# Norms by column chunks: the row scale moves from the norm's input to the results

## The chip, the cores and the metric

The kernel runs on one core of one Trainium2 chip. The metric is the device time of that core in microseconds. The five engines are named as the profile names them: PE (TensorE, matmuls; PEld its weight loads), DVE (VectorE), ACT (ScalarE), POOL (GpSimd) and SP (SyncE, which issues most DMAs). A change of 0.2% is 5 us here.

## The reference

256 tokens of width 2048 pass through one block and then two more layers. Every layer begins with the same norm, `x / sqrt(mean(x*x) + eps) * gain`, and its result is multiplied by a wide weight matrix:

```python
h = x
a = rms_norm(h, g_mix);  proj = a @ w_in;  h = h + attention(proj) @ w_out
m = rms_norm(h, g_moe);  h = h + hier_moe(m, ...)
n = rms_norm(h, g_ple);  h = h + sigmoid(n @ w_ple_gate) * (p @ w_ple)
x = rms_norm(h, g_final)                       # the first block's result
a = rms_norm_2(x, rec_norm);  rec = a @ rec_w_in
x = x + concat(rg_lru(rec), hgrn2(rec) * silu(rec)) @ rec_w_out      # recurrence
a = rms_norm_2(x, att_norm);  att = a @ att_w_in
x = x + diff_attention(att) @ att_w_out
```

In the recurrent layer `rg_lru` follows a causal convolution of four taps along the tokens, its output is multiplied by `silu` of another part of `rec`, and the second half (`hgrn2`) takes `q`, `f`, values and a gate from `rec`. In the last layer q and k pass a norm per head. The scale `1 / sqrt(mean + eps)` is one number per token, so `(x * scale * gain) @ w` equals `(x * gain) @ w * scale`.

## The kernel before

**Products.** All large products are exact to about fp32: each operand is split in a high and a low part, and three matmuls are summed. The activations lie in `x_hi`, `x_lo` (or `y_hi`, `y_lo`), 16 blocks of 128 channels by 256 tokens. A weight matrix is read in chunks of 512 columns (`W`), a chunk in 8 units of two 128-row blocks. A unit goes through a ring of four slots: SP issues its two DMAs into `raw` (`load_unit`), ACT copies it to `w_hi` (`high`, L255), DVE takes the difference into `w_lo` (`low`, L260), PE multiplies (`product`, L316). ACT's and DVE's step for unit j+4 stands in their order beside PE's unit j (`splits`), and it waits until PE has used unit j. Chunks take turns in two PSUM tiles, `out_ps`; a product may begin when the semaphore `out_free` says that the tile two chunks back was read. Where a product is wanted by channel, its result has channels on partitions and 256 tokens in a row; else it has tokens on partitions.

**Order.** The program of each engine is written by hand. Everything that is not a product stands in `hooks`, functions called ahead of a given unit of a given chunk, on each engine apart; nothing is moved by a scheduler. All engines run in order.

**The norms.** Before the first product (`mix`), after the gated product of the first block (`final`, then `rec`) and before the last layer (`att`) the norm is done at once: ACT squares tokens 0 to 127 (L366), DVE tokens 128 to 255 (L372), then root (L358) and reciprocal (L362), then both scale their rows into `xn` (L408, L415), and only then PE transposes `xn` in eight fills of four 128x128 blocks (`norm_fill`, L438) in the PSUM banks of `mix`; ACT writes `x_hi` out of them with the gain (L403), DVE `x_lo` (L425). In `rec` and `att` the last two fills stand at unit 1 of the product behind. The norms `moe` and `ple` are done another way ("late"): their fills are taken from `h` itself, chunk by chunk while the product ahead runs, and the scale is put on results later. `final` also rewrites all of `h` (L2302).

**The start.** SP issues x (two DMAs of 1 MB), the tables, eight vectors of 8 KB and two convolution arrays, and then the weights of `w_in`. POOL issues seven broadcast rows at the same time. PE first turns the vectors (L2076), which ACT copies to `cols`.

**Results.** ACT reads nearly all product results: the projections of the first layer (`proj_out`, L2174), `x_out` (L1161), Silu of the gate (L1200) and the gates' sigmoids (L1175) of `rg`, and `q_out`, `f_out`, `v_out`, `s_out` of the second half. In `rg` each of four groups has two products of 8 units and two short ones of one unit (the gates); they take the two PSUM tiles in turn.

## Time and profile before

| | us |
|---|---|
| median of 3 runs | 2475.79 (2472.76 to 2476.28) |
| the profiled execution, device time | 2475.08 |
| its span, first to last instruction | 2473.3 |
| PE busy | 2365.2 (96%) |
| DVE busy | 1721.3 (70%) |
| ACT busy | 1430.0 (58%) |
| mean granted TensorE clock | 0.983 |

The span is 1.8 us shorter than the device time of the same execution; what lies outside it is not in the profile. A timeline row gives the start, the length, the engine, the line, the instruction with what it writes and reads, how many follow each other, and in brackets how long the engine stood idle ahead of it and who ended that. In a row of a stretch the busy time of each engine is followed by the granted clock, where 1.00 is 2.4 GHz and 0.50 is 1.2 GHz.

### The profile page before, as it was taken

The numbers are of one execution on the slowest core, as the hardware profiler recorded it, in microseconds if no ns is written. First come the engines' busy times: TensorE is split into PE (matmuls) and PEld (weight loads), VectorE is DVE, ScalarE is ACT, GpSimd is POOL, SyncE is SP. The second block draws the span as 40 slices with busy tenths as digits, with TensorE's granted clock in tenths as the row PEclk, the third lists the DMA queues.
The fourth block names the chain that finished last, engine by engine and source line by source line (L and its number), as shares of the span: only waits on it lengthen the run. The fifth ranks groups of instructions, "written<-read, shape, count | busy, mean of one in ns | idle before, by whom it ended". The sixth has DMA issues, their size and how long they took to land.

```text
span 2473.3 us, 40083 instructions
## 1 busy us (share of the span) xinstructions
PE 2365.2 (96%) x13278; PEld 2067.3 (84%) x13278; DVE 1721.3 (70%) x2265; ACT 1430.0 (58%) x1748; POOL 15.7 (1%) x26
## 2 busy tenths in 40 slices
PE   6999897999999999997999999999999989999999
PEld 6999786887888878786999898989888878888887
DVE  4566465888989889755777656776867566666654
ACT  4454343877868787754666545555554455565553
POOL 1000000000000000000000000000000000000000
PEclk9999898999999999998999999999999999999999
DMA  5544453999989999663556655444454545555555
GB/s 167 162 132 145 135 181 120 335 349 312 376 299 374 329 341 368 213 194 112 174 169 189 205 189 169 151 154 151 146 162 145 180 144 187 178 168 180 169 179 163
DMA packets 278458, 506.48 MB, mean 205 GB/s; under 512 B 30929, under 2 KB 37345, under 8 KB 277825
## 3 DMA queue, kind: packets, MB, share of 16 engines
q1 hardware_dynamic: 276960, 499.66, 61.4%
q0 software_dynamic: 1376, 5.24, 0.8%
q8 instruction: 72, 1.18, 0.2%
q14 instruction: 50, 0.40, 0.0%
HBM read 502.55 MB, written 2.10 MB: 204 GB/s over the span
## 4 chain that ended last, share of the span: by engine, by line
PE 87%; DVE 4%; ACT 4%; issue 2%; DVEq 1%; DMA 1%; ACTq 1%; SPq 0%; POOL 0%
PE out_ps L316 77%; PE mix L1376 2%; PE mix L947 2%; ACT w_hi L255 1%; DVE w_lo L260 1%; PE mix L438 1%; PE mix L551 1%; PE mix L979 0%; PE out_ps L2095 0%; DVEq L1525 0%; DVE x_lo L425 0%; ACTq L1441 0%; PE mix L560 0%; SPq L1995 0%; PE mix L1005 0%
## 5 line engine op out<-in xcount | busy, mean ns | idle before, releaser
L260 DVE TENSOR_TENSOR w_lo<-raw,w_hi 128x1024 fp32r<-128x1024 f32 x756 | 918.1, 1224 | 588.5 <-ACT w_hi L255 565.5
L255 ACT ACTIVATE w_hi<-raw 128x1024 fp32r<-128x1024 f32 x756 | 799.5, 1059 | 769.7 <-PE out_ps L316 735.0
L316 PE MATMUL out_ps<-w_hi,x_hi 128*128 128x512 f32 x1728 | 684.9, 396 | 1.6 <-DVE x_lo L958 1.6
L316 PE MATMUL out_ps<-w_hi,x_lo 128*128 128x512 f32 x1728 | 674.4, 390 | 0.0
L316 PE MATMUL out_ps<-w_lo,x_hi 128*128 128x512 f32 x1728 | 673.6, 390 | 0.0
L316 PE MATMUL out_ps<-x_hi,w_hi 128*128 128x256 f32 x1408 | 405.2, 288 | 5.7 <-DVE w_lo L260 3.7
L316 PE MATMUL out_ps<-x_lo,w_hi 128*128 128x256 f32 x1408 | 400.1, 284 | 0.0
L316 PE MATMUL out_ps<-x_hi,w_lo 128*128 128x256 f32 x1408 | 400.1, 284 | 0.0
L316 PEld LDWEIGHTS out_ps<-w_hi,x_lo 128*128 128x128 f32 x1728 | 324.7, 188 | 68.8
L316 PEld LDWEIGHTS out_ps<-w_hi,x_hi 128*128 128x128 f32 x1728 | 325.2, 188 | 65.7 <-issue 1.8
L316 PEld LDWEIGHTS out_ps<-w_lo,x_hi 128*128 128x128 f32 x1728 | 325.2, 188 | 63.9
L316 PEld LDWEIGHTS out_ps<-x_hi,w_hi 128*128 128x128 f32 x1408 | 272.1, 193 | 8.3 <-issue 6.8
L316 PEld LDWEIGHTS out_ps<-x_lo,w_hi 128*128 128x128 f32 x1408 | 272.0, 193 | 0.2
L316 PEld LDWEIGHTS out_ps<-x_hi,w_lo 128*128 128x128 f32 x1408 | 271.8, 193 | 0.0
L260 DVE TENSOR_TENSOR w_lo<-work,w_hi 128x1024 fp32r<-128x1024 f32 x192 | 226.7, 1222 | 45.0 <-ACT w_hi L255 39.2
L255 ACT ACTIVATE w_hi<-work 128x1024 fp32r<-128x1024 f32 x192 | 200.9, 1059 | 66.4 <-PE out_ps L316 66.3
L316 PE MATMUL out_ps<-w_hi,y_hi 128*128 128x512 f32 x528 | 208.7, 395 | 1.6 <-DVE y_lo L660 0.9
L316 PE MATMUL out_ps<-w_hi,y_lo 128*128 128x512 f32 x528 | 206.6, 391 | 0.0
L316 PE MATMUL out_ps<-w_lo,y_hi 128*128 128x512 f32 x528 | 206.5, 391 | 0.0
L316 PEld LDWEIGHTS out_ps<-w_hi,y_hi 128*128 128x128 f32 x528 | 99.8, 189 | 22.5 <-DVE y_lo L660 1.3
L316 PEld LDWEIGHTS out_ps<-w_hi,y_lo 128*128 128x128 f32 x528 | 99.7, 189 | 20.9
L316 PEld LDWEIGHTS out_ps<-w_lo,y_hi 128*128 128x128 f32 x528 | 99.9, 189 | 20.2
(366 smaller groups left out, 1915.4 us busy)
## 6 DMA issues: line engine op xcount, KB each, us to landing
raw<-rec_w_in SPq DMA_DIRECT2D x384, 256.0 KB, 2.9
raw<-att_w_in SPq DMA_DIRECT2D x256, 256.0 KB, 2.9
raw<-w_in SPq DMA_DIRECT2D x128, 256.0 KB, 2.9
raw<-w_gate SPq DMA_DIRECT2D x128, 256.0 KB, 4.4
raw<-w_up SPq DMA_DIRECT2D x128, 256.0 KB, 4.9
work<-w_gate SPq DMA_DIRECT2D x128, 256.0 KB, 4.1
work<-w_up SPq DMA_DIRECT2D x128, 256.0 KB, 4.7
raw<-w_down SPq DMA_DIRECT2D x128, 256.0 KB, 4.4
```

The costliest lines, as they stand in the source:

```text
L255: act.activation(w_hi[:, slot], raw_at(rslot), ACT.Copy).then_inc(high_ready, 1)
L260: dve.tensor_tensor(w_lo[:, slot], raw_at(fl.raw_slot(j)), w_hi[:, slot], ALU.subtract).then_inc(low_ready, 1)
L316: mm = pe.matmul(o, lhs, rhs, start=first and q == 0, stop=k == last and q == 2, skip_group_check=by_channel)
L438: i = pe.transpose(nm.bank(f, kk * T + t * P, P), (h if nm.late else xn)[:, t, k * P:k * P + P], ident)
L551: pe.matmul(bank(n % 2, 0, T), q[lo:hi, P:T], k[lo:hi, :], start=True, stop=True)
L947: m = pe.matmul(bank(2 + b % 2, dd * P, P), xn[:, t, k * P:k * P + P], select_f[:, t, :], start=t == 0, stop=t == 1)
L1376: m = pe.matmul(bank(2 * (l % 2) + q // 4, (q % 4) * P, P), kk[:, n, t * P:t * P + P], qq[:, n, t * P:t * P + P], start=True, stop=True)
```

## The change

All norms now take the way of `moe` and `ple`: PE turns columns of `h` as they come, without the scale. `Norm` names for each chunk what it waits for. The scale of a token is put on what the product gives. Where the result has tokens on partitions, ACT's copy takes it as its scale, in two instructions of 512 columns for one of 1024 (`by_token_out`, `values_out`). Where it has channels on partitions, the scale is needed as a row: DVE writes two diagonals (`spread_scale`), PE multiplies ones with them (`spread_pe`), DVE keeps the row (`keep_token_scale`) and multiplies results with it (`times_token_scale`). These results were read by ACT before and are read by DVE now: seven chunks of the first layer (`keys_out`), x and s of each group of `rg` (`x_scaled`, `s_scaled`), q and f of each group of the second half (`q_scaled`, `f_scaled`). The two Silus behind them stay on ACT and work in place on what DVE wrote.

`final` leaves its scale out of `h` as well: `final_rows` multiplies `h` with the gain only, `late_var` puts the kept scale (twice) into the sum of squares of `rec`, and `add_to_h` multiplies with it when the recurrent result is added. `ple` writes its parts to `y`, so that `rec` can write `x` while that product runs.

At the start SP issues one gain vector, the identity, and then x by chunks of 512 columns between the first weights. The other vectors and tables stand behind, and POOL's rows wait for the last chunk of x.

```diff
+        def late_squares(act, nm, c, read=None):
             act.drain()
-            act.wait_ge(h_chunk, nm.chunks + c + 1)
+            act.wait_ge(*nm.ready[c])
             for t in range(NT):
-                act.activation(wk(nm.squares + t * W, W), h[:, t, c * W:(c + 1) * W], ACT.Square,
-                               accum_out=chunk_sq[:, t, c:c + 1])
+                m = act.activation(wk(nm.squares + t * W, W), h[:, t, c * W:(c + 1) * W], ACT.Square,
+                                   accum_out=nm.sums[:, t, c:c + 1])
...
-        def late_var(dve, nm):
+        def late_var(dve, nm, before=None):
+
             dve.wait_ge(norm_s["sums"], nm.n + 1)
-            dve.tensor_reduce(sum_sq, chunk_sq, AX.X, ALU.add)
+            dve.tensor_reduce(sum_sq, nm.sums, AX.X, ALU.add)
             dve.drain()
+            for _ in range(2 if before is not None else 0):
+                dve.tensor_tensor(sum_sq, sum_sq, before, ALU.mult)
+                dve.drain()
             dve.tensor_scalar(var, sum_sq, 1.0 / D, EPS, ALU.mult, ALU.add).then_inc(norm_s["var"], 1)
...
+        def spread_scale(dve, diag):
+
+            dve.drain()
+            for t in range(NT):
+                m = dve.tensor_scalar(wk(diag + t * P, P), ident, scale[:, t:t + 1], None, ALU.mult)
+            m.then_inc(norm_s["spread"], 1)
+
+        def spread_pe(pe, diag, n):
+            pe.wait_ge(norm_s["spread"], n + 1)
+            for t in range(NT):
+                m = pe.matmul(bank(3, T + t * P, P), kept("ones"), wk(diag + t * P, P), start=True, stop=True)
+            m.then_inc(norm_s["by_token"], 1)
+
+        def keep_token_scale(dve, n):
+            dve.wait_ge(norm_s["by_token"], n + 1)
+            dve.tensor_copy(token_scale[:], bank(3, T, T))
+            dve.drain()
+
+        def times_token_scale(dve, out, ps):
+            return dve.tensor_tensor(out, ps, token_scale[:].unsqueeze(1).to_broadcast([P, 4, T]), ALU.mult)
...
-            if nm.late:
-                pe.wait_ge(h_chunk, nm.chunks + f // 2 + 1)
+            pe.wait_ge(*nm.ready[f // 2])
...
-                    i = pe.transpose(nm.bank(f, kk * T + t * P, P), (h if nm.late else xn)[:, t, k * P:k * P + P], ident)
+                    i = pe.transpose(nm.bank(f, kk * T + t * P, P), h[:, t, k * P:k * P + P], ident)
...
+        def by_chunk(part, eng, nm):
+            return lambda c: (part(eng, nm, 2 * c), part(eng, nm, 2 * c + 1))
+
+        def fill_hooks(pe, nm, fills):
+
+
+            def at_unit(j):
+                if j in fills:
+                    by_chunk(norm_fill, pe, nm)(fills[j])
+                pe.wait_ge(norm_s["low"], nm.turns + j + 1)
+
+            return {j: lambda j=j: at_unit(j) for j in range(UNITS)}
...
+            if kept_scale is None:
+                dve.tensor_tensor(hs, ps[:], hs, ALU.add).then_inc(out_free, 1)
+            else:
+                for t in range(NT):
+                    m = dve.scalar_tensor_tensor(hs[:, t, :], hs[:, t, :], kept_scale[:, t:t + 1], ps[:, t, :], ALU.mult,
+                                                 ALU.add)
+                m.then_inc(out_free, 1)
...
-        def act_rg(act, fl):
-            def x_out(g):
-                chunk_done(act, fl)
-                act.activation(rg_x[:, :, PAD:PAD + T], by_channel(fl), ACT.Copy).then_inc(out_free, 1)
-                act.drain().then_inc(rg["x"], 1)
-
+        def act_rg(act, fl, head):
...
-                splits(high, act, fl, hooks=recurrence(g - 1) if g else None)
-                splits(high, act, fl, hooks={0: lambda: x_out(g), 4: lambda: conv_high(g)})
-                chunk_done(act, fl)
-                act.activation(rg_s, by_channel(fl), ACT.Silu).then_inc(out_free, 1)
+                splits(high, act, fl, hooks=recurrence(g - 1) if g else head)
+                splits(high, act, fl, hooks={4: lambda: conv_high(g)})
+                act.wait_ge(rg["s"], g + 1)
+                act.activation(rg_s, rg_s, ACT.Silu).then_inc(rg["silu"], 1)
...
+            def x_scaled(g):
+                chunk_done(dve, fl)
+                if g == 0:
+                    keep_token_scale(dve, 1)
+                times_token_scale(dve, rg_x[:, :, PAD:PAD + T], by_channel(fl)).then_inc(out_free, 1)
+
+            def s_scaled(g):
+                chunk_done(dve, fl)
+                times_token_scale(dve, rg_s, by_channel(fl)).then_inc(out_free, 1)
+                dve.drain().then_inc(rg["s"], 1)
...
-                splits(low, dve, fl, hooks=recurrence(g - 1) if g else None)
-                splits(low, dve, fl, hooks={1: lambda: conv(g), 5: lambda: conv_low(g)})
-                splits(low, dve, fl, units=1)
+                splits(low, dve, fl, hooks=recurrence(g - 1) if g else head)
+                splits(low, dve, fl, hooks={0: lambda: x_scaled(g), 1: lambda: conv(g), 5: lambda: conv_low(g)})
+                splits(low, dve, fl, units=1, hooks={0: lambda: s_scaled(g)})
...
+            def q_silu(g):
+                act.wait_ge(hg["q"], g + 1)
+                act.activation(hq, hq, ACT.Silu)
+                act.drain().then_inc(hg["qsilu"], 1)
...
+            def q_scaled():
+                chunk_done(dve, fl)
+                times_token_scale(dve, hq, by_channel(fl)).then_inc(out_free, 1)
+                dve.drain().then_inc(hg["q"], 1)
+
+            def f_scaled(g):
+                chunk_done(dve, fl)
+                times_token_scale(dve, hf, by_channel(fl)).then_inc(out_free, 1)
...
+            head = {3: lambda: (late_var(dve, nm), by_chunk(norm_low, dve, nm)(CHUNKS - 1)), 4: lam_sums,
+                    5: lambda: norm_scale(dve, nm), 7: lam_out}
...
+            def vec(i, n):
+                return sp.dma_start(vec_rows[16 * i:16 * i + 16, 0, :], d[n].rearrange("a (k p) -> (a k) p", p=P))
+
+            vec(0, "g_mix").then_inc(gain_loads, 16)
+            sp.dma_start(ident, d["tables"][:, 0:P]).then_inc(gain_loads, 16)
+            w = d["w_in"][0]
+
+            def first_unit(j):
+                load_unit(sp, fl, j, [w[(UNIT_K * j + r) * P:(UNIT_K * j + r + 1) * P, W_IN[0][1] * W:(W_IN[0][1] + 1) * W]
+                                      for r in range(UNIT_K)])
+
+            x_cols = d["x"][0].rearrange("(t p) n -> p t n", p=P)
+            for c, units in enumerate(((0, 1), (2, 3), (), ())):
+                sp.dma_start(h[:, :, c * W:(c + 1) * W], x_cols[:, :, c * W:(c + 1) * W]).then_inc(x_chunk[c], 16)
+                for j in units:
+                    first_unit(j)
+            sp.dma_start(keep[:, P:], d["tables"][:, P:keep_n]).then_inc(start_loads, 16)
+            for i, n in enumerate(vec_names[1:], 1):
+                vec(i, n).then_inc(start_loads, 16)
...
-            pe.wait_ge(start_loads, 16 * 11)
-            pe.transpose(bank(3, 0, P), vec_rows[:, 0, :], ident)
-            pe.transpose(bank(3, P, 80), vec_rows[0:80, 1, :], ident[0:80, 0:80]).then_inc(vecs_turned, 1)
-            pe.wait_ge(vecs_ready, 1)
-            norm_pe(pe, norms["mix"])
-            def keys_and_values():
+            pe.wait_ge(gain_loads, 32)
+            pe.transpose(bank(3, 0, 16), vec_rows[0:16, 0, :], ident[0:16, 0:16]).then_inc(gain_turned, 1)
+            mixn = norms["mix"]
+            by_chunk(norm_fill, pe, mixn)(0)
...
+                    keys_and_values({0: lambda: (pe.wait_ge(vecs_ready, 1), spread_pe(pe, MIX_DIAG, 0))})
...
+                    if n == 0:
+                        hooks = joined(hooks, fill_hooks(pe, mixn, {1: 1, 3: 2, 5: 3}), {6: turn_vecs})
+                    product(pe, fl, x_parts, by_channel=name[0] != "v", hooks=hooks)
...
+                product(pe, fl, y_parts, hooks={5: lambda: by_chunk(norm_fill, pe, rec)(c - 1)} if c else {
...
-            norm_pe(pe, norms["rec"], fills=FIRST_FILLS)
...
+            turned = by_chunk(norm_fill, pe, norms["att"])
+            paired_pe(pe, fl, pe_hg(pe, fl), late={2: {2: lambda: turned(0), 5: lambda: turned(1)}, 3: {2: lambda: turned(2)}})
...
+            act.wait_ge(gain_turned, 1)
+            act.activation(cols[:, 0:KD], bank(3, 0, KD), ACT.Copy)
+            act.drain().then_inc(gain_ready, 1)
+            mix_high = by_chunk(norm_high, act, mixn)
+            for f in range(2):
+                norm_high(act, mixn, f)
+                high(act, fl, f)
+            high(act, fl, 2)
+            norm_high(act, mixn, 2)
+            high(act, fl, 3)
+            norm_high(act, mixn, 3)
...
+                splits(high, act, fl, hooks={0: lambda: sig_out(c - 1), 2: lambda: late_squares(act, final, c - 1, gated_squared),
+                                             4: lambda: late_squares(act, rec, c - 1), 6: lambda: turned(c - 1)} if c else
...
+            head = {0: lambda: sig_out(CHUNKS - 1), 1: lambda: late_squares(act, final, CHUNKS - 1, gated_squared),
+                    2: lambda: late_squares(act, rec, CHUNKS - 1), 3: lambda: (norm_root(act, final), turned(CHUNKS - 1)),
+                    4: lambda: norm_root(act, rec)}
...
+            def keys_out(name):
+                chunk_done(dve, fl)
+                ps = chunk_ps(fl)
+                if name == "kvb":
+                    for g in range(2):
+                        half = slice(g * B_DIM, (g + 1) * B_DIM)
+                        dve.tensor_tensor(kb[half, g, :], ps[half, 0, 0:T], token_scale[half, :], ALU.mult)
+                    for t in range(NT):
+                        dve.tensor_scalar(vb[:, t, :], ps[:, 1, t * P:t * P + P], scale[:, t:t + 1], None, ALU.mult)
+                    dve.drain().then_inc(p1_keys, 1)
+                else:
+                    half = int(name[-1])
+                    at_, n = {"qa": (qk, 0), "ka": (qk, A_HEADS), "qb": (qb, 0)}[name[:2]]
+                    times_token_scale(dve, at_[:, n + 4 * half:n + 4 * half + 4, :], by_channel(fl)).then_inc(p1_keys, 1)
+                dve.drain().then_inc(out_free, 1)
...
+            def final_rows(c):
+
+                dve.wait_ge(gated_squared, c + 1)
+                dve.wait_ge(ple_loads, 16)
+                at_ = slice(c * W, (c + 1) * W)
+                dve.tensor_tensor(h[:, :, at_], h[:, :, at_],
+                                  final_gain[:, at_].unsqueeze(1).to_broadcast([P, NT, W]), ALU.mult)
+                dve.drain().then_inc(h_chunk, 1)
...
+                splits(low, dve, fl, hooks={1: lambda: gate_out(c - 1), 3: lambda: final_rows(c - 1),
+                                            6: lambda: turned(c - 1)} if c else
...
-            gate_out(D // W - 1)
-            norm_stats_dve(dve, norms["final"])
-            dve.wait_ge(norm_s["scale"], norms["final"].n + 1)
-            dve.wait_ge(ple_loads, 16)
-            for t in range(NT):
-                dve.scalar_tensor_tensor(h[:, t, :], h[:, t, :], scale[:, t:t + 1], final_gain, ALU.mult, ALU.mult)
-            norm_dve(dve, norms["rec"])
-            head = dve_rg(dve, fl)
+            head = {0: lambda: gate_out(CHUNKS - 1), 1: lambda: final_rows(CHUNKS - 1), 2: lambda: late_var(dve, final),
+                    3: lambda: (norm_scale(dve, final), dve.drain(), late_var(dve, rec, first_scale), turned(CHUNKS - 1)),
+                    5: lambda: (norm_scale(dve, rec), dve.drain(),
+                                dve.tensor_tensor(scale, scale, first_scale, ALU.mult), spread_scale(dve, REC_DIAG))}
```

Two places where the rows of an engine's order move. SP at the start of the program, where `raw` is the first weights and `keep` the tables, before:

```order
L1992 DMA h<-x 128x2048 x2
L1993 DMA keep<-tables 128x608
L1995 DMA work<-g_mix 16x128
...
L1999 DMA work<-rg_conv_b 16x128
L234 DMA raw<-w_in 128x512 x16
L234 DMA raw<-w_in 128x256 x16
```

and in the changed kernel:

```order
L2048 DMA work<-g_mix 16x128
L2051 DMA keep<-tables 128x128
L2060 DMA h<-x 128x2x512
L239 DMA raw<-w_in 128x512 x4
L2060 DMA h<-x 128x2x512
L239 DMA raw<-w_in 128x512 x4
L2060 DMA h<-x 128x2x512 x2
L2063 DMA keep<-tables 128x480
...
L2068 DMA work<-rg_conv_b 16x128
L239 DMA raw<-w_in 128x512 x8
```

Four units of weights moved ahead of nine small arrays and most of the tables; the other four units of the first chunk stay behind them.

DVE in a group of `rg`, from the low part of the convolved x (`e_lo`) past the second product's end to the first step of the recurrence (`waits rg_gates`), before:

```order
L1258 TENSOR_TENSOR e_lo<-work,e_hi 128x1024 [waits rg_chigh]
L259 REGISTER_ALU
L260 TENSOR_TENSOR w_lo<-raw,w_hi 128x1024 [waits high_ready]
...
L1264 TENSOR_SCALAR work<-work,small 128x256 [waits rg_gates]
L1264 TENSOR_SCALAR work<-work,small 128x256 x3
```

and in the changed kernel:

```order
L1281 TENSOR_TENSOR e_lo<-work,e_hi 128x1024 [waits rg_chigh]
L264 REGISTER_ALU
L265 TENSOR_TENSOR w_lo<-raw,w_hi 128x1024 [waits high_ready]
...
L419 TENSOR_TENSOR work<-out_ps,token_scale 128x1024 [waits unit_used]
L264 REGISTER_ALU
L265 TENSOR_TENSOR w_lo<-raw,w_hi 128x1024 [waits high_ready]
...
L1287 TENSOR_SCALAR work<-work,small 128x256 [waits rg_gates]
L1287 TENSOR_SCALAR work<-work,small 128x256 x3
```

DVE has a new step here, the scaling of the gate's input (`s_scaled`), with three low parts of weights between it and `e_lo` and three between it and the recurrence. ACT's Silu, which waited for PE, waits for this step.

## Rows read from the trace of the kernel before

**Rows 1.** The page, the chain that ended last, by engine.

```profile
PE 87%; DVE 4%; ACT 4%; issue 2%; DVEq 1%; DMA 1%; ACTq 1%; SPq 0%; POOL 0%
```

**Rows 2.** Waits of PE over the whole span: us in total, times, longest.

```profile
PE mix L438 <- ACT work L408: 30.0, 3, 18.5
PE mix L2076 <- DMA work<-rg_conv_b: 15.4, 1, 15.4
...
PE out_ps L316 <- ACT work L1175: 2.8, 4, 0.7
...
PE mix L551 <- DMA work<-work: 1.7, 1, 1.7
```

**Rows 3.** Timeline 0 to 30 us: start us, us, engine line, what, [idle before].

```profile
0.74 0.88 SPq L1992 DMA_DIRECT2D h<-x  x2
...
11.32 0.91 SPq L234 DMA_DIRECT2D raw<-w_in  x2
...
18.57 6.38 PE L438 MATMUL mix<-keep,work 128*128 128x128 f32 x32 [2.59 <-ACT work L408]
...
19.70 6.56 ACT L403 ACTIVATE x_hi<-mix,cols 128x256 fp32r<-128x256 f32 x16 [1.22 <-PE mix L438]
```

**Rows 4.** DMA issues 0 to 70 us: count, KB each, us to landing.

```profile
h<-x SPq DMA_DIRECT2D x2, 1024.0 KB, 7.5
raw<-w_in SPq DMA_DIRECT2D x16, 128.0 KB, 2.2
```

**Rows 5.** Chain of waits (start us, us, what): the first product, and one later.

```profile
28.61 25.79 PE out_ps L316 x192
...
1154.03 43.21 PE out_ps L316 x360
```

**Rows 6.** Stretches (clock is third from last), and the transposes of one (ns min/median/max).

```profile
19.00:21.00 2.00, 2.00 (x12) 2.00 (x11) 0.34 (x1) 1.29 (x4) 1.63 (x2) 1.00 0.71 283
...
30.00:32.00 2.00, 2.00 (x12) 2.00 (x11) 1.87 (x2) 0.04 (x1) 0.00 (x0) 0.50 0.93 287
...
L438 PE MATMUL mix<-keep,work x6: 421/421/421, 19.0 to 20.1; 128*128 128x128 f32 x6
```

**Rows 7.** PE timeline behind the gated product, and transposes inside a later product.

```profile
1125.71 0.39 PE L316 MATMUL out_ps<-w_hi,x_lo 128*128 128x512 f32 x1
1144.64 5.38 PE L438 MATMUL mix<-keep,work 128*128 128x128 f32 x24 [18.55 <-ACT work L408]
1149.68 0.56 PE L316 MATMUL out_ps<-x_hi,w_hi 128*128 128x256 f32 x1
...
L438 PE MATMUL mix<-keep,work x8: 270/273/273, 1153.0 to 1153.8; 128*128 128x128 f32 x8
```

**Rows 8.** PE timeline ahead of the attention layer.

```profile
1991.97 5.28 PE L438 MATMUL mix<-keep,work 128*128 128x128 f32 x24 [8.85 <-ACT work L408]
1997.00 0.48 PE L316 MATMUL out_ps<-w_hi,x_hi 128*128 128x512 f32 x1
```

**Rows 9.** Chain of waits in the recurrence, first group, and DVE beside it.

```profile
1199.64 1.02 ACT work L1200
...
1204.61 46.34 PE out_ps L316 x384
...
1198.36 1.22 DVE L260 TENSOR_TENSOR w_lo<-raw,w_hi 128x1024 fp32r<-128x1024 f32 x1 [1.66 <-ACT w_hi L255]
```

**Rows 10.** Timeline of DVE and ACT in the recurrence, second group.

```profile
1288.74 5.17 DVE L1252 SCALAR_TENSOR_TENSOR work<-work,cols 128x256 f32<-128x256 f32 x12
1294.16 4.63 DVE L260 TENSOR_TENSOR w_lo<-raw,w_hi 128x1024 fp32r<-128x1024 f32 x4 [0.24 <-issue]
...
1302.74 1.06 ACT L255 ACTIVATE w_hi<-raw 128x1024 fp32r<-128x1024 f32 x1 [2.75 <-DMA raw<-rec_w_in]
```

**Rows 11.** Timeline of DVE: one 1024-column operation that reads PSUM.

```profile
1985.39 1.22 DVE L703 TENSOR_TENSOR h<-out_ps,h 128x1024 f32<-128x1024 f32 x1
```

**Rows 12.** Stretch of one group of the gated layer: PE, PEld, DVE, ACT.

```profile
1620.00:1730.00 110.00, 109.07 (x745) 100.74 (x745) 82.11 (x98) 59.47 (x59) 0.00 (x0) 1.00 0.48 153
```

372 lines of the change are left out of this document (189 added, 183 removed).

## The prediction

> **What bounds the kernel now.** Read first the chain that ended last [rows 1]: 87% of it is PE. So only time in which PE stands or works at less than its pace can be won, and an operation that ACT or DVE gains or loses counts only where PE waits for it. The waits of PE come next [rows 2]: the longest are 15.4 us for the last small vector at the start, and 30.0 us in three pieces, the longest 18.5, for ACT's rescaled rows (L408). The reader should see that these four waits are the norms that are done at once, and that everything else is pieces of some us. Then each of the three places in the timeline [rows 3, 7, 8], because the wait alone leaves out the transposes behind it. Last the places where the change gives DVE what ACT did [rows 9 to 12].
>
> **The start.** Before, the weights are issued behind x and twelve small arrays, from 10.9 us on (0.46 us an issue), PE transposes from 18.57 to 24.95, and the first product begins at 28.61 and ends at 54.40 [rows 3, 5]. A later product makes 360 such matmuls in 43.21 us, 0.12 each, so 24 of them, a unit, take 2.88 us, and the first 192 would take 23.0; they took 25.79, so 2.75 us went to the clock of 0.50 behind PE's idle time [rows 5, 6].
>
> After, the second DMA of unit 0 is the fifth that SP issues: 0.74 + 4 x 0.46 = 2.6 us. Its landing is not shown. Bounds from the rows: 2.2 us for 128 KB, 7.5 us for x with 2 MB and POOL's rows under way [rows 4]; I take 4.0, as 1.1 MB stand in front and POOL now waits. So it lands at 6.6 (4.8 to 10.1). ACT's high part takes 1.06 [rows 10], DVE has a fill's low part (about 0.82, as ACT's fill: 6.56 us for eight) and then the unit's (1.22) [rows 3, 9]: with some semaphores the first product begins at 10 (8 to 13). It then takes 23.0, the same 2.75 at the low clock, and three chunks of transposes inside it at 0.8 us for eight at full clock [rows 7], 2.4 in all. The ACT order there is dense (squares, high parts of fills and weights for units 4 to 7, whose DMAs are issued only behind the nine small ones, near 16 us): I add 1.2 us of waiting near unit 4. End: 10 + 29.4 = 39.4, against 54.40: -15.0. Ahead of the second chunk PE waits for the diagonals and multiplies ones with them, 1.0 us. Net -14.0; with the bounds above and up to 3 us of such waits -9 to -17.
>
> A weighing: all through the first fills the row shows a granted clock of 1.00, and yet the transposes take 421 ns each, where those inside a later product take 273 [rows 6, 7]. By the granted clock alone, the early product would begin at full pace and the 2.75 us would fall away. The Trainium skill (TensorE: Matmul & The Clock Gate, What's actually happening) says that the throttled state is the default and activity releases it; by that the early start pays as before, which is what the 421 ns say too. I go by the durations. The skill (DMA: Bandwidth & Descriptors, Anatomy of one DMA) puts a DMA at about 2.0 us plus bytes over 436 GB/s; as an estimate from that page, 1.1 MB would be in at 2.6 + 2.0 + 0.9 = 5.5 us at best with everything behind one another, and the sum would be a microsecond smaller.
>
> **Keys.** The first attention scores already wait 1.7 us for the doubled keys [rows 2]. ACT made them right behind a high part. DVE makes them behind its low part, 1.22 us later, and with one more small instruction: +1.5 us (0 to 2.5).
>
> **Final and rec.** The last matmul of the gated product starts at 1125.71 and the next product at 1149.68; less 0.25 for the matmul itself that is 23.7 us, and 0.8 for the eight transposes inside that product: 24.5 [rows 7]. After, all 32 transposes stand inside products, 3.2 us, and two matmuls with ones, 0.3. The cover must hold: for each chunk ACT's sigmoid, DVE's gate, ACT's squares and DVE's gain (1.22 each on DVE, 1.3 to 1.5 on ACT) follow one another, each behind one weight unit. I follow them at a pace of 2.7 us a unit: gate written 7.7 us into the chunk, squares 9.2, h ready 12.9, PE's fill due at 13.6. That holds by 0.7 us; each microsecond beyond would cost one, three times over. In the first product of the recurrence the last chunk is ready at 7.8, due at 8.6; its low parts at 15, due at 18; the diagonals at 18.6, due at 21. -21.0 (-18 to -22).
>
> **Att.** Idle 8.85, transposes from 1991.97 to 1997.00 at the low clock, 0.8 later: 14.7 [rows 8, 7]. After 3.2: -11.5 (-10 to -12). lam's small steps go behind weight units; nobody waits for them.
>
> **The recurrence, where the change speaks against itself.** In each group the second product's end starts a chain that PE waits for: high part, table load, Silu (1199.64 to 1200.66), high part, table load, sigmoids out of the first gate product, and only then is the PSUM tile free for the next x product, at 1204.61 [rows 9]; PE waits 0.7 us at L1175, four times [rows 2]. After, Silu waits for DVE: DVE's low part ends at 1198.36 + 1.22 = 1199.6, the scaling takes 1.22 [rows 11], with drain 1200.9, and Silu ends at 1201.95, not 1200.66. The table load is ahead of the wait and hidden. The tail behind is the same, so PE waits 1.3 us longer a group, 5.2 in four. In groups 2 to 4 DVE is already late: convolution to 1293.9, four low parts without a gap, and ACT waits 2.75 us for a DMA that was issued late for that [rows 10]; x's scaling adds 1.22 there, and about 0.5 of it reaches the end of the product: +1.5. Together +6.7. Bounds: 0 if the chain has room I don't see, 4 x (1.3 + 1.22) = 10.
>
> **Hidden.** q and f of the gated layer: DVE is busy 82.1 of 110 us in a group [rows 12], two more operations of 1.22 fit where it waits for ACT's high parts. Values and attention rows in two ACT instructions, the kept scale in h's additions: beside PE. Five further chunks of the first layer on DVE: beside PE. For all of these +0.9 (0 to 5, if each of some ten handovers shows half a microsecond).
>
> **Sum.** -14.0 + 1.5 - 21.0 - 11.5 + 6.7 + 0.9 = -37.4. Against the profiled execution's 2475.08: 2437.7. The runs' median is 0.7 above that execution: 2438.
>
> **Rivals.**
> 1. The scaling in the recurrence is hidden. For it: DVE stands idle 1.66 us ahead of that low part [rows 9]. Against it: that idle time lies ahead of the chunk's end. 2438 - 6.7 = 2431. Chance 0.13.
> 2. The start moves less: the loads of x and weights hinder each other and the nine small ones delay units 4 to 7, so that PE waits several times and stays at the low clock. For it: h<-x took 7.5 us [rows 4]. Against it: most of what was beside it is gone. With 8 us less: 2446. Chance 0.14.
> 3. DVE's new steps show in PE everywhere: 15 of them outside the recurrence (seven chunks of the first layer, eight of the gated one) at 1.22 us are 18 us: 2456 less the 2.4 already counted, 2454. For it: in the gated layer ACT and PE wait for DVE's levels. Against it: only pieces of a microsecond in rows 2. Chance 0.08.
> 4. Slower than before. All 23 results that DVE now reads stand at the head of its queue and wait for PE's last matmul of a chunk, with the low parts of the ring behind them. If PE runs its ring dry at each, it stands a high part and two DVE steps, 1.06 + 1.22 + 1.22 = 3.5 us [rows 10, 9, 11]: 23 x 3.5 = 80.5 against 46.5 won, 2475.1 - 46.5 + 80.5 = 2509. It decides from 46.5 / 23 = 2.0 us a handover on. Against it: the ring holds four units, 11.5 us of PE, and ACT did the same reads in the same places. Chance 0.03.
>
> **Chances.** Forecast 0.60, rivals 0.13, 0.14, 0.08 and 0.03, the rest 0.02 beyond. A measurement of this kernel tells from about 0.2%, 5 us. Faster 0.96, same 0.01, slower 0.03. Of the unknowns the start has the widest bounds (8 us), then the recurrence (10), the rest 5; the forecast's own range is 2430 to 2446. To hold 8 in 10 with rivals 1 and 2: 2427 to 2450.
>
> **What would show it.** First matmul of the first product near 10 us and the first at the second chunk near 40. No wait of PE for L408 or its like; the starts of the products on both sides of the old gaps within 1 us but for the eight transposes. The wait at the gates' sigmoids near 2.0 to 2.5 us instead of 0.7, with Silu released by DVE. The wait for the doubled keys near 3 us. I am wrong if PE's waits at the fills inside the gated product are above 1 us each, if the wait at the gates does not grow, or if the low clock lasts longer at the start than before.

## The result, and the profile after

The changed kernel takes 2458.98 us in the median of seven runs (2450.67 to 2463.64) against 2474.88 for the kernel before (2472.76 to 2476.28): ratio 0.9934, 95% interval 0.9925 to 0.9944. It is faster by 15.9 us, less than half of the 37.4 that were forecast, and lies above the range of 2427 to 2450. The profiled execution is one of its shorter ones: 2453.72 us, 21.4 less than the profiled execution before.

The spread is itself a result. The seven runs before the change lie within 3.5 us, the seven after it within 13, and they go with the clock: 2450.67 us at a mean granted clock of 0.987, 2463.64 at 0.980.

The page of the changed kernel, with the row that answers to [rows 1]:

```profile
span 2451.9 us, 40280 instructions
PE 2371.4 (97%) x13287; PEld 2069.4 (84%) x13287; DVE 1740.1 (71%) x2299; ACT 1429.8 (58%) x1819; POOL 15.8 (1%) x26
PE 85%; DVE 5%; ACT 4%; issue 2%; DVEq 2%; DMA 1%; ACTq 1%; SPq 0%; POOL 0%
```

Its waits of PE (us in total, times, longest), to be read beside [rows 2]:

```profile
PE out_ps L321 <- ACT work L1187: 7.4, 4, 1.8
...
PE mix L2148 <- DMA keep<-tables: 3.1, 1, 3.1
PE out_ps L321 <- DVE work L419: 3.0, 4, 0.8
PE mix L445 <- DMA h<-x: 3.0, 1, 3.0
...
PE mix L410 <- DVE work L404: 2.1, 1, 2.1
PE mix L561 <- DMA work<-work: 2.0, 1, 2.0
```

The 30.0 us for rescaled rows and the 15.4 for the last small vector are gone: what was to be removed was removed. In their place stand pieces. At the start there are 3.1 and 3.0 us for the first loads. The wait on the gates' sigmoids (L1187 now, L1175 before) has grown from 2.8 to 7.4 us, and one on the diagonals (L404) is new. The four waits on DVE's scaling (L419) are not new time: they stand where PE waited for ACT's Silu before the change, ahead of the first gate product, about as long:

```profile
PE out_ps L316 <- ACT work L1200: 2.7, 4, 0.7
```

Waits do not add up to the time, so the two executions are laid side by side at events that both have. The table gives when each event starts, and how far the changed kernel is ahead there:

| event | before | after | ahead | forecast |
|---|---|---|---|---|
| first matmul of the keys' product | 54.2 | 42.0 | 12.2 | 14.0 |
| first sum into `h` | 325.4 | 316.0 | 9.4 | 12.5 |
| third from last of the experts' sums into `h` | 1018.6 | 1011.2 | 7.4 | 12.5 |
| first table load for the gates' sigmoids, recurrence | 1201.6 | 1177.4 | 24.2 | 32.2 |
| first sum after the recurrence | 1406.4 | 1393.4 | 13.0 | 26.8 |
| second sum after the gated layer | 1941.9 | 1931.5 | 10.4 | 25.9 |
| first sum after the attention layer | 2422.1 | 2400.7 | 21.4 | 37.4 |
| end of the span | 2473.3 | 2451.9 | 21.4 | 37.4 |

The last column is the prediction's own sum up to there (the whole small term is booked in the gated layer, 1.3 of the 6.7 us ahead of the first sigmoids). At the last of the experts' sums, 1024.3 and 1018.1, the changed kernel is 6.2 us ahead; a fall of the clock at 1014 us stands between the two events. Between the recurrence's first sigmoids and the sum behind it 11.2 us are lost where 5.4 were forecast. The attention layer gives its 11.0 us as forecast (11.5). The rest goes in ones and threes, some of it where the change touched nothing.

### The profile page after: what moved, and what is told of

Read it like the earlier page. It is cut to its first block, busy times and chain, and to the rows that moved or that the text cites. A ratio compares the mean times of both kernels' runs of the same rounds, so it can differ in the third digit from the quotient of the medians.

```text
span 2451.9 us, 40280 instructions
## 1 busy us (share of the span) xinstructions
PE 2371.4 (97%) x13287; PEld 2069.4 (84%) x13287; DVE 1740.1 (71%) x2299; ACT 1429.8 (58%) x1819; POOL 15.8 (1%) x26
## 4 chain that ended last, share of the span: by engine, by line
PE 85%; DVE 5%; ACT 4%; issue 2%; DVEq 2%; DMA 1%; ACTq 1%; SPq 0%; POOL 0%
PE out_ps L321 75%; PE mix L1400 2%; DVE w_lo L265 2%; ACT w_hi L260 2%; PE mix L963 2%; PE mix L445 1%; PE mix L561 1%; PE mix L995 0%; DVE work L1275 0%; PE out_ps L2175 0%; DVEq L1557 0%; ACTq L1463 0%; PE mix L570 0%; PE mix L1707 0%; PE out_ps L2171 0%
## 5 line engine op out<-in xcount | busy, mean ns | idle before, releaser
L265 DVE TENSOR_TENSOR w_lo<-raw,w_hi 128x1024 fp32r<-128x1024 f32 x756 | 921.0, 1227 | 564.1 <-ACT w_hi L260 539.5
L321 PE MATMUL out_ps<-w_hi,x_hi 128*128 128x512 f32 x1616 | 643.3, 398 | 1.6 <-DVE x_lo L974 1.6
L321 PE MATMUL out_ps<-w_hi,x_lo 128*128 128x512 f32 x1616 | 632.1, 391 | 0.0
L321 PE MATMUL out_ps<-w_lo,x_hi 128*128 128x512 f32 x1616 | 631.4, 391 | 0.0
L321 PE MATMUL out_ps<-x_hi,w_hi 128*128 128x256 f32 x1408 | 406.8, 289 | 10.7 <-ACT work L1187 5.5
L321 PEld LDWEIGHTS out_ps<-w_hi,x_lo 128*128 128x128 f32 x1616 | 304.5, 188 | 64.9
L265 DVE TENSOR_TENSOR w_lo<-work,w_hi 128x1024 fp32r<-128x1024 f32 x192 | 226.7, 1222 | 46.3 <-ACT w_hi L260 40.3
L321 PE MATMUL out_ps<-w_hi,y_hi 128*128 128x512 f32 x640 | 252.8, 395 | 2.8 <-ACT work L1187 1.8
L321 PE MATMUL out_ps<-w_lo,y_hi 128*128 128x512 f32 x640 | 250.6, 392 | 0.0
L321 PE MATMUL out_ps<-w_hi,y_lo 128*128 128x512 f32 x640 | 250.6, 392 | 0.0
L321 PEld LDWEIGHTS out_ps<-w_hi,y_hi 128*128 128x128 f32 x640 | 121.2, 189 | 28.0 <-issue 2.0
L321 PEld LDWEIGHTS out_ps<-w_hi,y_lo 128*128 128x128 f32 x640 | 121.0, 189 | 25.5
L321 PEld LDWEIGHTS out_ps<-w_lo,y_hi 128*128 128x128 f32 x640 | 121.2, 189 | 24.5
```

The lines of the kernel that those rows point to most:

```text
L265: dve.tensor_tensor(w_lo[:, slot], raw_at(fl.raw_slot(j)), w_hi[:, slot], ALU.subtract).then_inc(low_ready, 1)
L321: mm = pe.matmul(o, lhs, rhs, start=first and q == 0, stop=k == last and q == 2, skip_group_check=by_channel)
```

## The first four runs: two suspects

**Suspect one, at the start.** In the changed kernel GpSimd's three clearings of memory wait for the turned vectors, and these are now turned at the seventh unit of the first product, not ahead of it. The timeline of DVE, POOL and PE in the changed kernel, from a time when PE is inside the first product (start us, us, engine line, what, [idle before]):

```profile
33.71 0.16 DVE L393 TENSOR_REDUCE norm_small<-norm_small 128x2 f32<-128x8 f32 x1
33.95 4.20 DVE L398 TENSOR_SCALAR norm_small<-norm_small 128x2 f32<-128x2 f32 x1
34.44 3.71 DVE L265 TENSOR_TENSOR w_lo<-raw,w_hi 128x1024 fp32r<-128x1024 f32 x1
...
34.29 1.83 POOL L2114 MEMSET e_hi<- 128x2048 f32 x1
36.04 1.83 POOL L2115 MEMSET e_lo<- 128x2048 f32 x1
37.79 0.34 POOL L2116 MEMSET select_t<- 128x256 f32 x1
...
41.39 1.00 PE L410 MATMUL mix<-work,keep 128*128 128x128 f32 x4 [2.13 <-DVE work L404]
```

Two numbers a partition should cost DVE 0.2 us, not 4.20; the instruction ends at 38.15, just behind the last clearing (38.13). It stands on the way to the first norm's scale and so to the diagonals, for which PE waits 2.13 us ahead of the keys' product. Before the change the same clearings ran from 16.8 to 20.6, when DVE waited for ACT anyway.

**Suspect two, in the recurrence.** The timeline of ACT and PE at the first group's gates:

```profile
1175.38 1.06 ACT L1212 ACTIVATE work<-work 128x1024 f32<-128x1024 f32 x1 [1.17 <-DVEq L1263]
1176.35 1.04 ACT L260 ACTIVATE w_hi<-raw 128x1024 fp32r<-128x1024 f32 x1
1177.41 1.28 ACT L1187 ACT_TABLE_LOAD   x1
1178.70 1.57 ACT L1187 ACTIVATE work<-out_ps,cols 128x256 f32<-128x256 f32 x4
...
1175.44 0.38 PE L321 MATMUL out_ps<-e_hi,w_hi 128*128 128x256 f32 x1 [0.74 <-DVE work L419]
1180.40 0.38 PE L321 MATMUL out_ps<-x_hi,w_hi 128*128 128x256 f32 x1 [1.83 <-ACT work L1187]
```

This is the chain of [rows 9] with DVE put into it: Silu (L1212) waits for the scaling, then high part, table load, sigmoids, and PE stands 1.83 us for a free tile where it stood 0.7. And behind this gap the granted clock falls from 1.00 to 0.50. Four 10 us stretches, each from about the gap on (clock third from last):

```profile
1180.00:1190.00 10.00, 9.60 (x67) 9.61 (x68) 5.07 (x8) 5.78 (x9) 0.00 (x0) 0.83 0.47 152
1235.00:1245.00 10.00, 8.17 (x69) 7.97 (x68) 5.09 (x8) 7.25 (x13) 0.00 (x0) 1.00 0.41 118
1290.00:1300.00 10.00, 8.16 (x56) 7.96 (x56) 2.97 (x3) 7.04 (x12) 0.00 (x0) 0.83 0.39 116
1350.00:1360.00 10.00, 8.82 (x32) 7.12 (x33) 4.25 (x7) 5.96 (x11) 1.07 (x2) 0.83 0.71 217
```

A mean of 0.83 over 10 us is 1.7 us lost at half clock. It happens behind three of the four gaps of 1.83 us, and behind none of the kernel before, where the gaps are 0.7. Theory: a gap of about 2 us is paid twice, once as a gap and, in some of the places, once more as a fall of the clock.

Four versions follow, the first of them the same: the changed kernel again, each suspect removed alone, both removed. The kernel before stood at 2474.8, 2475.5 and 2474.9 us beside the three groups of runs of this document, so medians of different groups can be compared to within about 1 us.

### The changed kernel again

> The changed kernel itself, run again to see what of its time repeats. Theory A (the gap of 1.84 us at the gates trips the half clock, and so do other gaps of 1.7 to 2.6 us, by where they happen to fall): the waits repeat to a tenth of a microsecond, the gap before the first gate product of each group in the recurrence is again 1.8 us, a fall of the granted clock follows it in two to four of the four groups, while the falls in unchanged stretches (870, 1014, 1837 in the profile at hand) come and go; median 2454 to 2462 us, ratio 0.993. Theory B (the changed kernel always takes the same time at each place, and the spread comes from elsewhere): falls at the same thirteen places as in the profile at hand.

2455.08 us (four runs, 2450.01 to 2461.03). The waits at the diagonals (2.13 us) and at the sigmoids (7.4 in four) are the same to a tenth of a microsecond; some others differ by up to 0.9, such as the one on the scaling in the last group, 1.29 us instead of 0.80. The falls differ more: behind the gates they come in two groups of four here, at 870 and 1014 us none comes, at 1842 one again. So theory B is out. What the expectation did not have is the place where the two executions differ most. Stretches of the changed kernel's first profile, then of this one (PE, PEld, DVE, ACT, POOL busy, clock, DMA share, GB/s):

```profile
40.00:45.00 5.00, 3.61 (x18) 3.64 (x19) 2.28 (x5) 0.76 (x1) 0.00 (x0) 0.66 0.41 123
45.00:60.00 15.00, 15.00 (x133) 15.00 (x133) 9.66 (x9) 7.43 (x7) 0.00 (x0) 1.00 0.59 178
```

```profile
40.00:45.00 5.00, 2.87 (x19) 2.81 (x18) 2.92 (x5) 1.43 (x3) 0.00 (x0) 0.83 0.47 138
45.00:60.00 15.00, 15.00 (x72) 15.00 (x72) 6.37 (x6) 4.24 (x4) 0.00 (x0) 0.50 0.36 111
60.00:78.00 18.00, 18.00 (x88) 18.00 (x88) 6.36 (x9) 4.24 (x4) 0.82 (x2) 0.51 0.45 141
```

The gap of 2.13 us is the same in both. Behind it the clock falls in both. In the first it comes back inside the keys' product, which takes 18.0 us (16.5 before the change). In the second PE never pauses and still works at 0.50 through nearly the whole product, which takes 30.4 us, and the clock comes back only in the next one: 133 and 72 matmuls in the same 15 us. At the first sum into `h` this execution is 2.1 us behind the kernel before, where the other is 9.4 ahead. That is the spread: of eleven runs of this kernel four lie between 2450.0 and 2453.7 and seven between 2458.3 and 2463.6. Only two of the eleven are profiled, one of each kind.

### Silu off the way

```
             splits(high, act, fl, hooks={4: lambda: conv_high(g)})
-            act.wait_ge(rg["s"], g + 1)
-            act.activation(rg_s, rg_s, ACT.Silu).then_inc(rg["silu"], 1)
             splits(high, act, fl, units=1)
+            act.wait_ge(rg["s"], g + 1)
             gates(g, 0)
...
-            recurrence = lambda g: {0: lambda: gates(g, 1), 2: lambda: rate_exp(g), 4: lambda: root(g),
+            def silu(g):
+                act.activation(rg_s, rg_s, ACT.Silu).then_inc(rg["silu"], 1)
+            recurrence = lambda g: {0: lambda: gates(g, 1), 1: lambda: silu(g), 2: lambda: rate_exp(g), 4: lambda: root(g),
```

> The gate's Silu is moved off ScalarE's way between the product and the gates' sigmoids: it now stands behind the second half of the sigmoids, at the next chunk's second unit. Theory A (the sigmoids come late because Silu waits for VectorE's scaling, and the 1.84 us gap this opens also lowers the clock): the four waits of 1.8 us at the gates fall to 0.7 or less, no fall of the clock stands behind them, a group's 53.2 to 54.7 us becomes 51.0 to 51.8, and the kernel gains 7 to 11 us on the changed kernel: median near 2449, ratio to the kernel before 0.989 to 0.990. Theory B (the price in the recurrence is VectorE's load, whatever ScalarE's order): the waits of 0.7 to 0.8 us on the scaling stay, and with them most of the loss; gain 0 to 4 us.

2451.04 us (2441.57 to 2452.41), by the medians 4.0 less than the changed kernel beside it. The wait on the sigmoids is 0.7 us in all instead of 7.4, and the stretch of the recurrence runs at full clock:

```profile
1160.00:1380.00 220.00, 212.04 (x1634) 204.78 (x1633) 167.14 (x205) 131.93 (x146) 1.07 (x2) 1.00 0.56 176
```

From the table load of one group's sigmoids to that of the next it takes 54.7 us, against 55.9 in the changed kernel where no fall comes and 57.4 where one does; in the kernel before it is 53.7. (The expectations count a group from other events, some 2.8 us shorter; the differences are the same within 0.2.) The median hides part of the gain, since three of the four runs here fall into the upper cluster of the changed kernel's times and only two of its own four beside them: upper against upper it is 2451.5 against 2460.3 in the mean, lower against lower 2441.6 against 2450.3, 8.8 and 8.7 us. That lies in theory A's 7 to 11, with four runs and a median that by itself would not say so. Not all comes back, 1.0 us a group is left, and part of theory B holds. It is not the 0.74 us on the scaling (L419): before the change PE waited 0.68 there for Silu. The wait that the kernel before does not have is the one on a late low half of DVE (L265) behind the convolution, 0.75 us in the changed kernel's second group and 1.19 here.

### Clearing early

```
+            pool.memset(e_hi[:].bitcast(F32), 0.0)
+            pool.memset(e_lo[:].bitcast(F32), 0.0)
+            pool.memset(select_t[:].bitcast(F32), 0.0)
+            pool.drain().then_inc(e_cleared, 1)
             pool.wait_ge(x_chunk[CHUNKS - 1], 16)
...
             pool.wait_ge(vecs_turned, 1)
             pool.dma_start(bias_tabs, d["tables"][:, a:a + 3 * SCORE]).then_inc(row_loads, 16)
-            pool.memset(e_hi[:].bitcast(F32), 0.0)
-            pool.memset(e_lo[:].bitcast(F32), 0.0)
-            pool.memset(select_t[:].bitcast(F32), 0.0)
-            pool.drain().then_inc(e_cleared, 1)
```

> GpSimd's three clearings of memory (4.0 us in all) stand at the head of its program, before VectorE has anything to do, where in the changed kernel they run at 34.3 to 38.1 us. Theory A (GpSimd's clearing holds VectorE up): VectorE's tensor_scalar of 128x2 takes 0.2 us instead of 4.20 and the low half beside it 1.2 instead of 3.71, the waits of 2.1 and 2.4 us before and in the keys' product shrink to under 1 us each, the fall of the clock behind them goes, the keys' product starts 1 to 2 us earlier and the kernel gains 2 to 5 us: median near 2455. Theory B (the long instruction is a wait that the record books as work): it stays at 4.20 us, gain under 0.5 us.

2447.27 us (2445.01 to 2449.56). DVE's instruction is short again, and the keys' product starts at 40.4 and takes 16.6 us at full clock. The timeline of DVE, the wait of PE, and a stretch:

```profile
34.34 0.17 DVE L398 TENSOR_SCALAR norm_small<-norm_small 128x2 f32<-128x2 f32 x1
34.84 1.23 DVE L265 TENSOR_TENSOR w_lo<-raw,w_hi 128x1024 fp32r<-128x1024 f32 x1 [0.33 <-ACT w_hi L260]
```

```profile
PE mix L410 <- DVE work L404: 0.3, 1, 0.3
```

```profile
40.00:58.00 18.00, 18.00 (x157) 18.00 (x158) 11.28 (x10) 9.09 (x9) 0.00 (x0) 1.00 0.63 192
```

So DVE was held up by GpSimd. The DMA that GpSimd issues ahead of the clearings stayed where it was, at 34.2 us, so it was the clearings. The gain was larger than expected, 7.8 us on the changed kernel beside it on the same chip and 11.7 on its eleven runs, since the expectation counted the gap and one short fall, not the long one. The second wait that it named, 2.4 us inside the keys' product, was a misreading: it stands ahead of the first product, at 10.7 us, and is 2.37 us here too.

The Trainium skill (SBUF — State Buffer, Who interferes with whom) says that a VectorE instruction in a two-port mode and a GpSimd instruction exclude each other for the whole instruction, and that whoever comes first wins. The trace agrees that it is a stop and not a slowdown, 4.20 us instead of 0.17; here DVE waited through all three clearings, which follow each other closely. Who came first the trace shows the other way round: the row of DVE's instruction starts at 33.95, that of the first clearing at 34.29, and still DVE waited. In which mode the instruction ran no row tells.

### Both

> Both edits together (Silu late, clearing early). If each works at its own place, the gains add: 9 to 15 us on the changed kernel, median near 2446, ratio to the kernel before about 0.988. If falls of the clock elsewhere make most of the difference between two versions, the sum differs from the two parts by up to 5 us, and the difference is in stretches whose code is the same.

2437.57 us (2435.41 to 2439.07); ratio to the kernel before 0.9848, interval 0.9832 to 0.9865. Against the changed kernel's 2458.98 that is 21.4 us, as much as the change gained in its profiled execution. The parts add: 7.8 by the medians and 8.7 by the clusters make 16.5, and the medians of the runs beside it give 17.5 (with 4.0, the medians' own difference for Silu, they would make only 11.8). This version beats both kernels. Run again, beside other versions:

> The version with both edits once more, beside the last one on the same chip: 2435 to 2439 us, as before, with falls of the clock at the doubled keys, in the attention and in the mixture's stretches, and none in the recurrence.

2437.04 us (2435.05 to 2441.82), ratio 0.9848 (0.9830 to 0.9866). Neither profile has a fall in the recurrence. The short ones elsewhere are at 66 and 721 us in the first and at 66, 571, 1012 and 1821 in the second, besides those in the first attention and ahead of the experts that every version has, the kernel before too.

## Testing the clock

### A gap by itself, ahead of the keys

Whether the gap lowers the clock, and not something that GpSimd does, can be tested with GpSimd out of the way. On the version with both edits DVE makes the diagonals three times more:

```
 def spread_scale(dve, diag):
     dve.drain()
+    for _ in range(3 if diag == MIX_DIAG else 0):
+        for t in range(NT):
+            dve.tensor_scalar(wk(diag + t * P, P), ident, scale[:, t:t + 1], None, ALU.mult)
+        dve.drain()
     for t in range(NT):
```

> The version with both edits (2437.6 us), in which VectorE makes the two diagonals ahead of the keys' product four times over, some 1.8 us more, so that TensorE waits there 2.1 us instead of 0.34; GpSimd clears early and holds nobody up. Theory A (the gap itself lowers the clock, and the low clock can last through the keys' product): a fall at 41 to 43 us in every run, and the times in two clusters, near 2441 where it is short and near 2450 where the keys' product takes 30 us instead of 16.6; median 2441 to 2450. Theory B (the long low clock of the changed kernel came of VectorE being held up by GpSimd, not of the gap): all runs within 2 us of 2439.5.

Six runs: 2439.82, 2440.73, 2450.04, 2453.28, 2453.94, 2454.15; median 2451.66. Two clusters, as theory A says: the lower one 2 to 3 us above the version without the gap, the upper one 12 to 17, in the mean 15. The profiled execution is of the upper one (2450.04): PE waits 2.03 us at the diagonals, and the keys' product takes 29.8 us.

```profile
45.00:60.00 15.00, 15.00 (x72) 15.00 (x72) 6.46 (x6) 4.23 (x4) 0.00 (x0) 0.50 0.37 114
60.00:75.00 15.00, 15.00 (x72) 15.00 (x72) 4.81 (x4) 4.23 (x4) 0.00 (x0) 0.50 0.46 141
```

The 1.7 us of added idle time cost 2 to 17. What decides between the short and the long fall is open: both have the same gap and the same work behind it. Four profiled executions have such a gap. In the one with the short fall the clock falls 0.2 us after PE's work begins again, in the three with the long one (the changed kernel's second, Silu off the way alone, and this one) 0.7 to 1.8 us after it; four are too few to make a cause of it.

### The size of the gap at the gates

On the version with the clearings early alone (2447.27 us). First half of DVE's scaling, which was the wrong lever; two of the four channel tiles stay without their scale, so the kernel leaves out a part of the layer:

```
-    times_token_scale(dve, rg_s, by_channel(fl)).then_inc(out_free, 1)
+    dve.tensor_tensor(rg_s[:, 0:2, :], by_channel(fl)[:, 0:2, :], ...).then_inc(out_free, 1)
```

> The version with the clearings early and Silu where the changed kernel has it (2447.3 us); VectorE scales only two of the four channel tiles of the gate's product (the two others are left as they stand in memory), so that the scaling takes 0.6 us instead of 1.22. Theory A (the gap also lowers the clock): the gaps of 1.84 us at the gates become 1.2 us, no fall of the clock stands behind them any more, and the gain is four times 0.6 us and the 4 to 6 us that the three or four falls cost: 6 to 8 us, median 2440 to 2441. Theory B (only the waits count, the falls would come anyway): 2.4 us or less, median 2445.

2444.04 us (2443.56 to 2445.71), 3.2 less; theory A missed. The gap did not become 1.2 us: PE still waits 1.84 on the sigmoids, and instead the wait on the scaling fell from 0.74 to 0.21 in three of the groups. PE's product and ACT's Silu are released by the same scaling, so its length moves both and leaves the distance between them. Two falls remain in the recurrence, behind two of the four gaps of 1.84, where the version it starts from has three. In the profiles these two make the recurrence 3.1 us shorter. That is no test of the theory, but it shows what the gap is made of: ACT's row behind the release.

Then half of Silu; two of the four channel tiles go without it:

```
-    act.activation(rg_s, rg_s, ACT.Silu).then_inc(rg["silu"], 1)
+    act.activation(rg_s[:, 0:2, :], rg_s[:, 0:2, :], ACT.Silu).then_inc(rg["silu"], 1)
```

> The version with the clearings early and Silu where the changed kernel has it (2447.3 us); ScalarE's Silu takes only two of the four channel tiles (the two others stay without it), so that it is 0.5 us shorter. The experiment before it halved VectorE's scaling and left the gap at 1.84 us, because the product and Silu are released by the same scaling: the gap is set by ScalarE's row behind it. Theory A (the gap lowers the clock): the gap before each next projection becomes 1.3 us, none of the four is followed by a fall, and the gain is 4 times 0.5 us and the 5 us of three falls: 6 to 7 us, median 2440 to 2441. Theory B (the gap's size does not decide on the falls): 2 us, median 2445.

2439.91 us (2439.47 to 2446.40), 7.4 less. The gaps are 1.4 us, and no fall follows any of them, nor the one of 1.74 us on the scaling in the last group:

```profile
PE out_ps L321 <- ACT work L1187: 5.6, 4, 1.4
```

```profile
1160.00:1380.00 220.00, 208.19 (x1560) 199.18 (x1559) 158.54 (x187) 128.51 (x144) 1.07 (x2) 1.00 0.56 181
```

So 0.4 us off each of four gaps, 1.8 in all, takes the falls away: theory A. In the two profiled executions the recurrence, from its first gates to the sum behind it, takes 5.5 us less, and three falls of 1.7 make 5.1 of them. The other 2 us of the median are not from the recurrence: the profile of this version also lacks falls at 66 and 1831 us, where the code is the same. Of its four runs one, at 2446.40, is 6.5 us above the others and has no profile.

All profiled executions together: gaps of 1.84 us at the gates were followed by a fall in ten places of sixteen (four executions), and none of the seven executions whose longest gap in the recurrence is 1.74 us or less has a fall there.

## Where the rest in the recurrence comes from

**DVE's scaling twice**, on the version with both edits:

```
+    times_token_scale(dve, rg_s, by_channel(fl))
+    dve.drain()
     times_token_scale(dve, rg_s, by_channel(fl)).then_inc(out_free, 1)
```

> The version with both edits (2437.6 us), in which VectorE scales the gate's product twice over in each of the four groups of the recurrence, 1.3 us more of its time, off ScalarE's way. Theory A (VectorE's scaling is hidden once Silu no longer waits for it): at most 0.5 us a group, 2437 to 2440 us, with no fall of the clock behind the gates. Theory B (VectorE's time is on the path there, by the low halves queued behind the scaling): 1.0 to 1.3 us a group and a fall of the clock behind those gaps that grow past 1.8 us, 2442 to 2448 us.

2443.71 us (2442.72 to 2444.51), 6.1 more. Theory B: DVE's work there is not hidden. With 1.3 us more of it the wait on the scaling grows by 1.3 in each group and a group by 0.9, from 54.7 to 55.6, and behind one of the four gaps, all of 2.04 us, the clock falls too. So the length of a gap does not decide alone: gaps of 1.84 us had more falls (three and two of four). The waits:

```profile
PE out_ps L321 <- DVE work L419: 8.2, 4, 2.0
```

**The scaling ahead of the low half.** `x_scaled` and `s_scaled` stand at hook 7 of the product they follow instead of hook 0 of the next, and wait for its eighth unit.

> The version with both edits, in which VectorE's two scalings of a group in the recurrence stand ahead of the last low half of the product they follow, not behind it: they start when the product ends, 1.7 us earlier, while that low half would still wait for ScalarE. Theory A (what is left of the loss in the recurrence is TensorE's wait for the scaling, which comes late by its place in VectorE's row): the waits on the scaling (3.9 us in four in the version with both edits) fall under 1 us, a group's 51.9 us becomes 51.0 to 51.3, median 2434 to 2435. Theory B (it is VectorE's work itself, 2.4 us more a group, in whichever place): within 1 us of the version with both edits.

2438.29 us (2435.35 to 2439.59), within 1 us of the version with both edits, and a group takes the same 54.7 us: no gain, theory A is wrong. The wait on the scaling is gone from its list, but this one is back:

```profile
PE out_ps L321 <- ACT work L1187: 4.9, 4, 1.2
```

The time is conserved. With the scaling earlier, the gates' product starts earlier and ends earlier, and PE meets the sigmoids' chain instead. About 1 us a group is what the recurrence pays for reading its results on DVE, in both orders that were tried with Silu out of the way.

**The order of the loads.** On the version with both edits SyncE issues the tables and the small vectors ahead of x and of the weights, the norm by chunks stays. This is not quite the old order, though the expectation says so: before the change x stood ahead of them, and only the weights behind.

> The version with both edits (Silu late, clearing early; 2437.6 us), in which SyncE again issues the tables and the nine small vectors ahead of the input's chunks and the first weights, as the kernel before did; the chunked norm stays. Theory A (the order of the issues carries a third or so of the gain at the start): nine small issues at 0.42 us and the tables stand before the first chunk of x, so x lands 4 to 5 us later, the keys' product starts at 44 to 46 us instead of 40.2, and the kernel takes 2441 to 2443 us. Theory B (the norm by chunks alone carries it, since the product is held by the splits of the weights): start within 1 us, 2437 to 2439 us.

2441.80 us (2439.29 to 2443.79), 4.2 more. The keys' product starts at 45.5 instead of 40.2. PE's wait for x grows by nearly as much, from 3.0 to 7.9 us. So with x and the weights behind the small loads 8.7 of the 14.0 us are left, by the norm by chunks and the rest of the change there. How the 14.0 would divide under the true old order is not shown. Later waits and falls give one or two microseconds back: at the end of the profiled execution 3.1 are left.

## Why the prediction was wrong, step by step

**The start, -14.0.** The first matmul of the product was to come near 10 us and came at 10.69, the product was to end with the diagonals at 14.0 ahead. The second load of its first unit took about 5 us to land where the sum took 4.0. The estimate that the prediction draws from the Trainium skill (DMA: Bandwidth & Descriptors, Anatomy of one DMA) has a slip: 1.1 MB at the rate that it quotes are 2.5 us, not 0.9, and the fit there is for DMAs that GpSimd issues. Nothing in the sum rests on it. With the clearings early the keys' product starts at 40.18 against 54.23: 14.05. In the changed kernel it is 12.2. The step that failed is "ahead of the second chunk PE waits for the diagonals and multiplies ones with them, 1.0 us". It followed SP's, PE's, ACT's and DVE's rows past the move of the small vectors, but not POOL's: the clearings hang on `vecs_turned` and moved with it, from 16.8 to 34.3 us, onto DVE's norm steps. The wait there became 2.13 us, and with the multiplications with ones, partly at the low clock, 2.8 us passed where 1.0 was taken.

**The clock.** No term of the sum stood for a fall behind a new gap. The prediction listed "the low clock lasts longer at the start than before" among the signs of being wrong, and it does: in one of the two profiled executions a product that should take 16.6 us takes 30, and by their times seven of the eleven runs are of this kind. The second profile (2459.62 us) is the one near the median. It is 21.9 us above the sum; 14.6 of them have come about by the first sum into `h`, 5.0 in the recurrence, 1.7 in the gated layer and 0.5 in the attention layer. Rival 2, a start that moves less because PE waits for loads and stays at the low clock, had the low clock and a wrong cause: inside the first product PE waits once, 0.6 us, and for DVE. Its 8 us lie between the 3.1 and the 14.6 that the two profiles have lost by the first sum into `h`.

**The recurrence, +6.7.** The mechanism was right as far as it went: Silu is released by DVE and the wait at the gates grew. The term was too small. The forecast was a wait of 2.0 to 2.5 us instead of 0.7; it is 1.83, and from the second group on PE waits 0.75 more on the low half behind the convolution, where it did not wait before. A group without a fall takes 55.9 us against 53.7 before, 2.2 more, where the terms give 1.3 and a share of 1.5. The first group's sigmoids are 1.6 us late: from the last gated sum to them the changed kernel needs 49.4 us, the version with Silu moved 47.8. Together about 8 us. On top come two or three falls of 1.7, which make 12 to 13.

**Final and rec, -21.0.** From the experts' sum in the table to the first sigmoids' table load the changed kernel gains 16.9 us in its first profile and 19.7 in the second; the difference is mostly a fall at 1014 us, 3.4 us lost, that only the first has. With the 1.6 of the recurrence's first group added back the second gives 21.3. That term was right, and the cover held: no wait of PE at a fill in the gated product is over 1 us.

**Att, -11.5.** 11.0 in both profiles.

**Keys, +1.5.** The wait for the doubled keys went from 1.7 to 2.0 us, and is 1.7 to 2.5 in the other versions whose keys' product ran at full clock. The term was too large by about 1; the lower bound, 0, was nearer. Where the keys' product is slow the wait is gone, hidden behind the lost time.

**Hidden, +0.9.** The gated layer lost 2.6 us, of which 1.7 are one fall at 1837 us behind a gap of 2.6; the kernel before has a gap there too, of 2.4, and no fall. What is left is 0.9.

The forecast of 2438 and the 2437.6 us of the version with both edits are not the same thing. That version has no Silu in the way, for which the forecast paid 5.2 us; so it is 4 to 5 us slower than the forecast's terms would make it, by DVE's scaling (1 us a group) and short falls.

What stays open: why the low clock lasts through the whole keys' product in some executions and not in others, and why of equal gaps some are followed by a fall and some are not. The changed kernel's falls at 870, 1014 and 1837 us stand behind gaps that the kernel before has too, the last one 0.2 us shorter, and the second profile lacks two of them. The Trainium skill (TensorE: Matmul & The Clock Gate, What's actually happening) says that what the gate looks at is not tied to the program's start, so that the same kernel differs from run to run. In the second half the traces agree: the two profiles of the changed kernel have falls at thirteen and at eight places. What the gate looks at no run here shows.

## What to carry to other kernels

When a step is moved, follow also what waits for it on the engines that do nothing of note: 4 us of clearing on GpSimd, harmless at 17 us, stopped VectorE at 34. And price a new gap of TensorE of about 2 us at more than its length, by where it falls: in the recurrence gaps of 1.4 us cost no clock, gaps of 1.8 cost 1.7 us more in two or three places of four, gaps of 2.0 in one of four, and a gap of 2.1 ahead of the keys' product cost up to 17. In the recurrence 0.4 us off each of four gaps gave 5.5 us. And run a kernel whose times spread often enough to see both clusters, with a profile of each.

## What the runs showed of the hardware

- A TENSOR_SCALAR of VectorE on 128x2 elements took 4.20 us in three profiled executions while GpSimd ran three MEMSETs back to back, 0.17 without them.
- The granted clock stayed at 0.50 through some 30 us of matmuls without a pause, behind a single gap of 2.0 to 2.1 us, in three of four profiled executions that have it; 72 matmuls in 15 us against 133.
- Gaps of 1.84 us in the recurrence were followed by a fall in ten places of sixteen, gaps of 1.4 us in none of four, gaps of 2.04 us in one of four.
